# Another order at the head of the expert stage: the gather's copies shared by chunk, router steps moved, counting in 16 bits

## The chip, the cores and the metric

The kernel runs on one core of a Trainium2 chip. The metric is the device time in microseconds (us) of one execution, as the median of several runs; less is better.

## The reference

Two blocks follow each other on 256 tokens of 2048 channels, all in f32. The change lies in the last part of the first block, the mixture of experts:

```python
p_group = softmax(h @ router_group)            # 4 groups
pg_top, g_idx = top_k(p_group, 1)
logits_e = (h @ router_expert).reshape(b, s, 4, 4)
sel = einsum('bsg,bsge->bse', one_hot(g_idx), logits_e)
top_vals, top_idx = top_k(sel, 2)
combine = sum(one_hot(g_idx * 4 + top_idx) * (pg_top * softmax(top_vals)))
for e in range(16):
    hid = silu(h @ w_gate[e]) * (h @ w_up[e])
    y = y + combine[..., e] * (hid @ w_down[e])
```

Ahead of it stand a pooling and a recurrent mixer and an attention on a memory; behind it a second block of two layers (input projections `z0`, `z1`, output projections `mix0`, `mix1`) and a final norm.

## The kernel before, in words

Every engine has its own instruction list, written by hand, with semaphores between them. Weights stream from memory in blocks of 128x2048 f32 (1 MB) in one fixed order (`STREAM`, line 104): the input projection, ..., the memory attention's output projection `wo` (16 blocks), `moe` (192 blocks), then the second block. The sync engine issues them in that order; each goes to one of eight rooms (`raw_rooms`, line 125), four always there and four that are open only for a part of the experts' blocks, and waits until VectorE has given the room up (`load`, line 459). Where a room is used for the first time it waits for what lay there before: the eighth, from block 11 on, lies on the untransposed rows and waits for the eight steps of `rows_lo`.

A product of f32 weights is made of three f16 products. ScalarE turns a block into its high part (`split`, line 630, recorded as L642), VectorE makes the low part from block and high part (L1285) and frees the room, and TensorE multiplies (high x high, low x high, high x low). For the experts two pairs of f16 blocks are held: ScalarE starts on block b when TensorE has finished block b - 4 (lines 634 and 635). A step n of the experts is the two blocks 2n and 2n + 1, called parts 0 and 1; blocks 0 to 15 (steps 0 to 7) are the gate weights of the first expert of each group, 16 to 31 the up weights, and so on; 64 steps of gate and up are followed by 32 of down.

Tokens are sorted by group ahead of the experts. The head does this:

- `pair` (line 2479) makes router logits and turns the tokens; VectorE picks each token's group (`first_max`, line 1786); TensorE counts the tokens of each group with five f32 products (lines 2517 to 2521); VectorE makes the token norm's inverse root (`inverse_root`, line 1801), then each token's place in 14 linked steps from the count (lines 1805 to 1818), and two f16 placement matrices (`place_h`, line 1821). TensorE does 14 spare matmuls meanwhile (line 2611), which nothing reads.
- ScalarE makes f16 rows `rows_hi` (line 943, in four quarters of two instructions), VectorE their low parts `rows_lo` (line 1761).
- `gather(c)` (TensorE, line 2523) makes the sorted transposed chunk c of 16, its high part from `rows_hi` and its low part from `rows_lo`, two matmuls of 448 columns each, in PSUM. ScalarE copies the high part of every chunk (`gather_hi`, line 972), VectorE the low part (`gather_lo`, line 1856). Chunks 0 and 1 are gathered ahead of step 0; in steps 0 to 6 each block gathers one more chunk behind its first six matmuls: `gather(2n + 2 + part)`. Block b needs both copies of chunk b.
- The rest of the router stands in VectorE's list between splits: `groups_left` in step 0, `best_two` in step 2, `place_rows` (the wide f32 placements that return the tokens) in steps 3 and 4, `combine` in step 5 (lines 1915 to 1923). ScalarE does their two pairs of exps in steps 2 and 4 (lines 1028 to 1037), the first with a table load.
- In step 7 TensorE transposes the wide placements and multiplies them with the combine weights (`turn_places`, line 2536, matmuls L2543 and L2550), behind the first six matmuls of block 14. It waits for the copies of all 16 chunks, both wide placements and `combine`. ScalarE copies them (`place_turned`), VectorE reads the weights (`weigh`, line 1860, between its wait for block 15 and split 19); the first up block waits for that. At the end of a gate pass ScalarE makes four SiLUs (`silu`, line 982) ahead of its next split.

In the order of the lists: ScalarE does `rows_hi` 0 to 3, splits 2 and 3, `gather_hi` 0 and 1, then per part a `gather_hi` and the split of block 2n + 4 + part. VectorE does the placement, `rows_lo(0)`, the owner steps (which group has the spare slots, lines 1824 to 1826, read by TensorE as registers), `gather_lo` 0 and 1, `rows_lo(1)`, splits 2 and 3, `rows_lo` 2 and 3, and then the same kind of parts.

Of the kernel before, what the change touches and what calls it, by code (L numbers as in the profile page):

```python
# [124 lines left out]
def raw_rooms():  # L125
# [3 lines left out]
    for b in range(total):  # L129
        j = b - first  # L130
        open_ = list(range(RAW))
        if 0 <= j < n:
            open_ += [4] * (j >= 6) + [5] * (7 <= j < 126) + [6] * (j >= 7) + [7] * (11 <= j < 150)
        r = min(open_, key=lambda r: last[r])
        uses[r], last[r] = uses[r] + 1, b
        rooms.append((r, uses[r]))
# [60 lines left out]
def build(nc, A, table, const_at, columns, router, out):  # L197
    ctx = ExitStack()
    with ctx:
# [64 lines left out]
        one_h = sb("one_h", [P, 1], F16)  # L264
        ada_hi = sb("ada_hi", [P, ADA_N], F16)
# [30 lines left out]
        LO_AT = {"ga": 0, "weight": KC, "t": KC + 1, "y": KC + 1 + 4 * TILES}  # L296
# [156 lines left out]
        def _(sp):  # L453
# [5 lines left out]
            def load(ph, j, src):  # L459
# [5 lines left out]
                elif r in (5, 6):  # L465
                    done(sp, "wo", 15)
                elif r == 7:
                    sp.wait_ge(S("rows_lo"), 8)
# [150 lines left out]
        def _(act):  # L619
# [306 lines left out]
            act.activation(SM[:, 40:41], eps[:, :], ACT.Sqrt)  # L926

# [39 lines left out]
            for q in range(1, 4):  # L967
                rows_hi(q)
            split("moe", 2)
            split("moe", 3)  # L970

            def gather_hi(c):
                act.wait_ge(S("moe_mm"), MM_AT["ga"] + c + 1)
                act.activation(xs_hi[:, c, :], gather_bank(c, 0), ACT.Copy).then_inc(S("moe_hi"), 1)  # L974
# [32 lines left out]
            gather_hi(1)  # L1007
            for n in range(MOE_STEPS):
                f, last = n // 8, n % 8 == 7
                for part in range(2):  # L1010
                    ending = last and part == 1
                    if ending and n < MOE_STEPS - 1:
# [3 lines left out]
                    if n == 7 and part == 0:  # L1016
                        place_turned()
# [10 lines left out]
                    if n == 2 and part == 1:  # L1028
# [205 lines left out]
        def _(dve):  # L1234
# [526 lines left out]
            def rows_lo(q):  # L1761
                dve.wait_ge(S("rows_hi"), 2 * q + 2)
                for a in range(TT):
                    dve.scalar_tensor_tensor(h_rows_lo[:, a, 512 * q:512 * q + 512], raw_rows[:, a, 512 * q:512 * q + 512], r_inv[:, a:a + 1],
                                             h_rows_hi[:, a, 512 * q:512 * q + 512], ALU.mult, ALU.subtract).then_inc(S("rows_lo"), 1)
# [9 lines left out]
            mx, shift, ssm, pg, eq, gsel = v2(40, 1), v2(48, 4), v2(56, 1), v2(58, 1), v2(60, 4), v2(68, 4)  # L1775
# [46 lines left out]
            rows_lo(0)  # L1822
# [33 lines left out]
            def gather_lo(c):  # L1856
                dve.wait_ge(S("moe_mm"), MM_AT["ga"] + c + 1)
                dve.tensor_copy(xs_lo[:, c, :], gather_bank(c, 1)).then_inc(S("moe_lo"), 1)  # L1858
# [28 lines left out]
            gather_lo(1)  # L1887
            rows_lo(1)
            split("moe", 2)
            split("moe", 3)  # L1890
            rows_lo(2)
            rows_lo(3)
            for n in range(MOE_STEPS):
                f, last = n // 8, n % 8 == 7
                for part in range(2):
                    ending = last and part == 1
                    if ending and n < MOE_STEPS - 1:
# [3 lines left out]
                    if n == 7 and part == 1:  # L1901
                        weigh()
# [12 lines left out]
                    if part == 1:  # L1915
                        if n == 0:
                            groups_left()
                        if n == 2:
# [3 lines left out]
                        if n in (3, 4):  # L1922
                            place_rows(n - 3)
# [276 lines left out]
        def _(pe):  # L2200
# [313 lines left out]
            gsel = RT[:, 68:76]  # L2514
            pe.wait_ge(S("r_dve"), 2)
            counted = MB[:, 0, 0:12]
            pe.matmul(counted[:, 0:4], const("upper"), gsel[:, 0:4], start=True, stop=True, skip_group_check=True)
            pe.matmul(counted[:, 4:8], const("upper"), gsel[:, 4:8], start=False, stop=False, skip_group_check=True)
            pe.matmul(counted[:, 4:8], ones[:, :], gsel[:, 0:4], start=False, stop=True, skip_group_check=True)
# [453 lines left out]
```

## Time and profile before

| what | value |
|---|---|
| median of three runs | 2107.47 us (2106.94 to 2107.79) |
| profiled execution, its own time | 2106.58 us |
| its span in the trace | 2104.8 us |
| TensorE busy | 2051.7 us (97%) |
| VectorE busy | 1748.3 us (83%) |
| ScalarE busy | 1195.1 us (57%) |
| bytes read and written | 593.25 MB, 282 GB/s over the span |

The own time holds the span and a little around it. Times in rows are microseconds from the start of the span unless marked ns; a matmul's end is modelled, so a busy TensorE is not one at its peak. PE is TensorE, PEld its weight loads, DVE VectorE, ACT ScalarE, SP the sync engine that issues the transfers. In brackets stands how long the engine was idle ahead of an instruction and what ended that. PEclk is the clock that TensorE was granted: 1.00 is 2.4 GHz, 0.50 is 1.2 GHz.

### The profile page before, as it was taken

The numbers are of one execution on the slowest core, as the hardware profiler recorded it, in microseconds if no ns is written. First come the engines' busy times: TensorE is split into PE (matmuls) and PEld (weight loads), VectorE is DVE, ScalarE is ACT, GpSimd is POOL, SyncE is SP. The second block draws the span as 40 slices with busy tenths as digits, with TensorE's granted clock in tenths as the row PEclk, the third lists the DMA queues.
The fourth block names the chain that finished last, engine by engine and source line by source line (L and its number), as shares of the span: only waits on it lengthen the run. The fifth ranks groups of instructions, "written<-read, shape, count | busy, mean of one in ns | idle before, by whom it ended". The sixth has DMA issues, their size and how long they took to land.

```text
span 2104.8 us, 42665 instructions
## 1 busy us (share of the span) xinstructions
PE 2051.7 (97%) x19032; PEld 1655.8 (79%) x19032; DVE 1748.3 (83%) x1660; ACT 1195.1 (57%) x1069; POOL 41.3 (2%) x40
## 2 busy tenths in 40 slices
PE   8999999999999999999999999999999999999998
PEld 7889888888889946555555568888888788888887
DVE  7885787988887798999999998999568789995655
ACT  5554644444434577887878864356554443565543
POOL 0002300000000000000000000000000000000000
PEclk9999999999999999999999999999999999999999
DMA  7854487788888878999999977874458778744552
GB/s 299 319 200 161 167 318 266 285 314 319 312 321 308 299 282 341 420 421 420 421 420 414 405 296 288 296 257 161 143 178 302 281 298 301 252 166 142 180 200 101
DMA packets 95718, 593.25 MB, mean 282 GB/s; under 512 B 10664, under 2 KB 10824, under 8 KB 36784
## 3 DMA queue, kind: packets, MB, share of 16 engines
q1 hardware_dynamic: 94912, 583.73, 74.0%
q0 software_dynamic: 624, 6.80, 0.8%
q8 instruction: 150, 2.46, 0.5%
q14 instruction: 32, 0.26, 0.0%
HBM read 588.39 MB, written 2.10 MB: 281 GB/s over the span
## 4 chain that ended last, share of the span: by engine, by line
PE 66%; DVE 17%; DMA 11%; ACT 3%; issue 3%; SPq 0%; DVEq 0%; POOL 0%; ACTq 0%; POOLq 0%
PE GB L2220 50%; DVE w_lo L1285 6%; DMA W<-w_ada 4%; PE GB L2646 4%; DVE W L1285 4%; PE MB L2646 3%; DMA Z<-w_ada 2%; ACT w_hi L642 2%; DMA raw<-w_down 2%; DVE W L1256 1%; DVE Z L1256 1%; DMA raw<-w_gate 1%; DMA raw<-w_up 1%; DMA Z<-w_up 1%; PE MB L2818 1%
## 5 line engine op out<-in xcount | busy, mean ns | idle before, releaser
L642 ACT ACTIVATE w_hi<-raw 128x2048 f16<-128x2048 f32 x294 | 561.2, 1910 | 710.4 <-PE GB L2220 687.8
L1285 DVE SCALAR_TENSOR_TENSOR w_lo<-raw,w_hi 128x2048 f16<-128x2048 f32 x294 | 674.1, 2294 | 245.9 <-ACT w_hi L642 244.8
L2220 PE MATMUL GB<-H,w_hi 128*128 128x256 f16 x4352 | 717.4, 273 | 18.2 <-DVE w_lo L1285 12.2
L2220 PE MATMUL GB<-H,w_lo 128*128 128x256 f16 x2176 | 593.2, 273 | 0.0
L2220 PEld LDWEIGHTS GB<-H,w_hi 128*128 128x128 f16 x4352 | 421.4, 98 | 84.0 <-DVE w_lo L1285 16.6
L2220 PEld LDWEIGHTS GB<-H,w_lo 128*128 128x128 f16 x2176 | 213.0, 98 | 24.7
L2220 PE MATMUL GB<-w_hi,H 128*128 128x256 f16 x1280 | 210.8, 273 | 0.9 <-DVE w_lo L1285 0.9
L1256 DVE SCALAR_TENSOR_TENSOR W<-W,SM 128x1024 f32<-128x1024 f32 x120 | 153.8, 1282 | 36.1 <-DMA W<-w_ada 32.8
L2220 PE MATMUL GB<-w_lo,H 128*128 128x256 f16 x640 | 174.4, 273 | 0.0
L2220 PE MATMUL GB<-Z,w_hi 128*128 128x256 f16 x1024 | 170.0, 274 | 3.6 <-DVE w_lo L1285 3.6
L2220 PE MATMUL GB<-W,w_hi 128*128 128x256 f16 x1024 | 168.0, 273 | 2.1 <-DVE w_lo L1285 2.1
L1285 DVE SCALAR_TENSOR_TENSOR W<-raw,W 128x2048 f16<-128x2048 f32 x68 | 154.4, 2286 | 3.4 <-ACT W L642 3.2
L642 ACT ACTIVATE W<-raw 128x2048 f16<-128x2048 f32 x68 | 129.6, 1912 | 30.4 <-PE GB L2646 8.1
L2220 PE MATMUL GB<-Z,w_lo 128*128 128x256 f16 x512 | 140.3, 274 | 0.0
L2220 PE MATMUL GB<-W,w_lo 128*128 128x256 f16 x512 | 139.6, 273 | 0.0
L2220 PEld LDWEIGHTS GB<-w_hi,H 128*128 128x128 f16 x1280 | 124.6, 98 | 17.4 <-DVE w_lo L1285 1.8
L2220 PEld LDWEIGHTS GB<-Z,w_hi 128*128 128x128 f16 x1024 | 100.3, 98 | 16.7 <-DVE w_lo L1285 4.5
L2220 PEld LDWEIGHTS GB<-W,w_hi 128*128 128x128 f16 x1024 | 99.9, 98 | 14.1 <-DVE w_lo L1285 2.6
L1988 DVE SCALAR_TENSOR_TENSOR Y<-Y,PC 128x256 f32<-128x256 f32 x240 | 99.6, 478 | 0.0
L2646 PE MATMUL MB<-W,Z 128*64 (+1 forms) x864 | 85.9, 353 | 3.5 <-DVE W L1285 2.0
L2646 PE MATMUL GB<-W,Z 128*64 (+1 forms) x864 | 86.5, 353 | 2.0 <-ACT Z L974 1.7
L2646 PE MATMUL GB<-w_hi,Z 128*64 (+1 forms) x576 | 84.8, 359 | 2.6 <-DVE Z L1858 1.5
(485 smaller groups left out, 2806.9 us busy)
## 6 DMA issues: line engine op xcount, KB each, us to landing
raw<-w_in SPq DMA_DIRECT2D x144, 1024.0 KB, 5.0
W<-w_ada SPq DMA_DIRECT2D x128, 512.0 KB, 5.6
raw<-w_out SPq DMA_DIRECT2D x48, 1024.0 KB, 5.2
raw<-w_down SPq DMA_DIRECT2D x41, 1024.0 KB, 10.7
raw<-w_gate SPq DMA_DIRECT2D x34, 1024.0 KB, 10.2
raw<-w_up SPq DMA_DIRECT2D x32, 1024.0 KB, 11.9
Z<-w_ada SPq DMA_DIRECT2D x64, 512.0 KB, 6.0
raw<-xattn_wk SPq DMA_DIRECT2D x16, 1024.0 KB, 5.2
```

The costliest lines, as they stand in the source:

```text
L642: act.activation(w, raw_at[r], ACT.Copy, scale=W_SCALE).then_inc(hi_done, 1)
L1256: dve.scalar_tensor_tensor(sums, w, SM[:, 24 + k:25 + k], sums, ALU.mult, ALU.add).then_inc(ada_used[n % 2], 1)
L1285: dve.scalar_tensor_tensor(lo, raw_at[r], W_SCALE, hi, ALU.mult, ALU.subtract).then_inc(raw_taken[r], 1)
L1988: dve.scalar_tensor_tensor(ca[:, c, :], CU[:, c, k // 4:k // 4 + T], col("conv_w_2", l * TAPS * 4 + k), ca[:, c, :], ALU.mult, ALU.add).th ...
L2220: last = pe.matmul(o, a, m, start=first, stop=end and w_part is lo, skip_group_check=True)
L2646: ins = pe.matmul(o_bank(j, k)[r:r + SLOT], x[:, c0 + c, at_:at_ + SLOT], v, start=kh == 0 and c == 0 and part == 0, stop=kh == 7 and c == ...
L2818: ins = pe.matmul(banks[:, n // 2, n % 2 * T:n % 2 * T + T], w[:, k, n * P:n * P + P], x[:, k, :], start=n % 2 == 0 and k == 0, stop=k == ...
```

## The change

- Odd chunks: ScalarE copies both parts, VectorE only the low parts of even chunks; the semaphore counts follow.
- ScalarE's list: only quarters 0 and 1 of the high rows ahead of the first copies, quarter 2, split 2 and quarter 3 behind them, split 3 in step 0. VectorE's list: `rows_lo(0)` in two halves of 256 columns, split 2, then split 3 and quarters 2 and 3 of the low rows in steps 0 and 1.
- `gather` waits for just the rows that it reads; TensorE waits for the owner behind chunk 1 instead of ahead of it.
- The count is done with f16 operands (`gsel` in f16, and two f16 tables that ScalarE makes early in `wo`); 9 spare matmuls instead of 14.
- Moved: `groups_left` from step 0 to 2, `best_two` from 2 to 3, `place_rows` from 3 and 4 to 4 and 6, the first exps from 2 to 3; `turn_places` from behind the first six matmuls of block 14 to behind all 24; ScalarE's `place_turned` from part 0 to part 1 of step 7, ahead of its wait for block 15, and VectorE's `weigh` ahead of that wait.
- The eighth room opens at block 13 instead of 11 and waits for ten steps of `rows_lo`.

```diff
@@ -130,7 +130,7 @@
-            open_ += [4] * (j >= 6) + [5] * (7 <= j < 126) + [6] * (j >= 7) + [7] * (11 <= j < 150)
+            open_ += [4] * (j >= 6) + [5] * (7 <= j < 126) + [6] * (j >= 7) + [7] * (13 <= j < 150)
@@ -262,6 +262,8 @@
+        ones_h = sb("ones_h", [P, P], F16)
+        upper_h = sb("upper_h", [P, P], F16)
@@ -293,7 +295,7 @@
-        LO_AT = {"ga": 0, "weight": KC, "t": KC + 1, "y": KC + 1 + 4 * TILES}
+        LO_AT = {"ga": 0, "weight": KC // 2, "t": KC // 2 + 1, "y": KC // 2 + 1 + 4 * TILES}
@@ -465,7 +467,7 @@
-                    sp.wait_ge(S("rows_lo"), 8)
+                    sp.wait_ge(S("rows_lo"), 10)
...
             def load_ada(n):
@@ -924,6 +926,9 @@
+            act.wait_ge(S("consts"), 16)
+            act.activation(ones_h[:, :], ones[:, :], ACT.Copy)
+            act.activation(upper_h[:, :], const("upper"), ACT.Copy)
...
             def pair_squares(p, ph="wo"):
@@ -964,13 +969,12 @@
-            for q in range(1, 4):
-                rows_hi(q)
-            split("moe", 2)
-            split("moe", 3)
+            rows_hi(1)
...
             def gather_hi(c):
...
+                if c % 2:
+                    act.activation(xs_lo[:, c, :], gather_bank(c, 1), ACT.Copy)
...
             def place_turned():
@@ -1005,16 +1009,21 @@
             gather_hi(0)
             gather_hi(1)
+            rows_hi(2)
+            split("moe", 2)
+            rows_hi(3)
             for n in range(MOE_STEPS):
...
                     ending = last and part == 1
+                    if n == 7 and part == 1:
+                        place_turned()
...
                     if n < 7:
...
-                    if n == 7 and part == 0:
-                        place_turned()
+                    if n == 0 and part == 0:
+                        split("moe", 3)
@@ -1025,7 +1034,7 @@
-                    if n == 2 and part == 1:
+                    if n == 3 and part == 1:
@@ -1758,11 +1767,12 @@
-            def rows_lo(q):
+            def rows_lo(q, n0=0, n1=512):
...
+                d = slice(512 * q + n0, 512 * q + n1)
...
-                    dve.scalar_tensor_tensor(h_rows_lo[:, a, 512 * q:512 * q + 512], raw_rows[:, a, 512 * q:512 * q + 512], r_inv[:, a:a + 1],
-                                             h_rows_hi[:, a, 512 * q:512 * q + 512], ALU.mult, ALU.subtract).then_inc(S("rows_lo"), 1)
+                    dve.scalar_tensor_tensor(h_rows_lo[:, a, d], raw_rows[:, a, d], r_inv[:, a:a + 1], h_rows_hi[:, a, d],
+                                             ALU.mult, ALU.subtract).then_inc(S("rows_lo"), 1)
...
             def v2(a, n):
@@ -1772,7 +1782,8 @@
-            mx, shift, ssm, pg, eq, gsel = v2(40, 1), v2(48, 4), v2(56, 1), v2(58, 1), v2(60, 4), v2(68, 4)
+            gsel_h = RT[:, 68:72].bitcast(F16)
+            mx, shift, ssm, pg, eq, gsel = v2(40, 1), v2(48, 4), v2(56, 1), v2(58, 1), v2(60, 4), gsel_h.rearrange("p (t n) -> p t n", t=2)
@@ -1819,7 +1830,7 @@
-            rows_lo(0)
+            rows_lo(0, 0, T)
@@ -1854,8 +1865,9 @@
             def place_rows(t):
...
             def gather_lo(c):
-                dve.wait_ge(S("moe_mm"), MM_AT["ga"] + c + 1)
-                dve.tensor_copy(xs_lo[:, c, :], gather_bank(c, 1)).then_inc(S("moe_lo"), 1)
+                if c % 2 == 0:
+                    dve.wait_ge(S("moe_mm"), MM_AT["ga"] + c + 1)
+                    dve.tensor_copy(xs_lo[:, c, :], gather_bank(c, 1)).then_inc(S("moe_lo"), 1)
...
             def weigh():
@@ -1885,21 +1897,23 @@
             gather_lo(0)
             gather_lo(1)
+            rows_lo(0, T, 2 * T)
...
-            split("moe", 3)
-            rows_lo(2)
-            rows_lo(3)
             for n in range(MOE_STEPS):
...
                     ending = last and part == 1
+                    if n == 7 and part == 1:
+                        weigh()
...
                     if n < 7:
...
-                    if n == 7 and part == 1:
-                        weigh()
+                    if n == 0 and part == 0:
+                        split("moe", 3)
+                    if (n, part) in ((0, 1), (1, 0)):
+                        rows_lo(2 + n)
@@ -1913,14 +1927,14 @@
                     if part == 1:
-                        if n == 0:
+                        if n == 2:
...
-                        if n == 2:
+                        if n == 3:
...
-                        if n in (3, 4):
-                            place_rows(n - 3)
+                        if n in (4, 6):
+                            place_rows(n // 2 - 2)
@@ -2511,31 +2525,33 @@
-            gsel = RT[:, 68:76]
+            gsel = RT[:, 68:72].bitcast(F16)
...
-            pe.matmul(counted[:, 0:4], const("upper"), gsel[:, 0:4], start=True, stop=True, skip_group_check=True)
-            pe.matmul(counted[:, 4:8], const("upper"), gsel[:, 4:8], start=False, stop=False, skip_group_check=True)
-            pe.matmul(counted[:, 4:8], ones[:, :], gsel[:, 0:4], start=False, stop=True, skip_group_check=True)
-            pe.matmul(counted[:, 8:12], ones[:, :], gsel[:, 0:4], start=False, stop=False, skip_group_check=True)
-            pe.matmul(counted[:, 8:12], ones[:, :], gsel[:, 4:8], start=False, stop=True, skip_group_check=True).then_inc(S("r_pe"), 1)
+            pe.matmul(counted[:, 0:4], upper_h[:, :], gsel[:, 0:4], start=True, stop=True, skip_group_check=True)
+            pe.matmul(counted[:, 4:8], upper_h[:, :], gsel[:, 4:8], start=False, stop=False, skip_group_check=True)
+            pe.matmul(counted[:, 4:8], ones_h[:, :], gsel[:, 0:4], start=False, stop=True, skip_group_check=True)
+            pe.matmul(counted[:, 8:12], ones_h[:, :], gsel[:, 0:4], start=False, stop=False, skip_group_check=True)
+            pe.matmul(counted[:, 8:12], ones_h[:, :], gsel[:, 4:8], start=False, stop=True, skip_group_check=True).then_inc(S("r_pe"), 1)
...
             def gather(c):
-                if c == 1:
-                    pe.wait_ge(S("owner"), 1)
...
-                    pe.wait_ge(S("moe_lo"), LO_AT["ga"] + c - 1)
-                if c % 4 == 0:
-                    pe.wait_ge(S("rows_lo"), c // 2 + 2)
+                    pe.wait_ge(S("moe_lo"), LO_AT["ga"] + c // 2)
+                if c == 2:
+                    pe.wait_ge(S("rows_lo"), 4)
+                if c and c % 4 == 0:
+                    pe.wait_ge(S("rows_lo"), c // 2 + 4)
...
+                    if c == 0:
+                        pe.wait_ge(*((S("rows_lo"), 2) if low else (S("rows_hi"), 2)))
...
             def turn_places():
...
-                pe.wait_ge(S("moe_lo"), LO_AT["ga"] + KC)
+                pe.wait_ge(S("moe_lo"), LO_AT["ga"] + KC // 2)
@@ -2608,12 +2624,13 @@
-            spare(14, GB[:, 3, 0:P])
+            spare(9, GB[:, 3, 0:P])
...
             gather(0)
             gather(1)
+            pe.wait_ge(S("owner"), 1)
...
             for n in range(MOE_STEPS):
@@ -2629,7 +2646,7 @@
-                        pe.wait_ge(S("moe_lo"), LO_AT["ga"] + 2 * n + c + 1)
+                        pe.wait_ge(S("moe_lo"), LO_AT["ga"] + n + 1)
@@ -2652,7 +2669,7 @@
                         if n < 7 and k == 0:
...
-                        if n == 7 and c == 0 and k == 0:
+                        if n == 7 and c == 0 and k == TILES - 1:
```

## Rows read from the trace of the kernel before

**Rows 1.** The chain of waits from 715 to 900 us: start us, us, what.

```profile
750.23 0.86 PE MB L2533 x4
751.10 2.39 PE GB L2646 x24
...
789.72 1.70 issue
791.42 1.28 PE MB L2543 x10
792.71 2.13 PE MB L2550 x20
```

**Rows 2.** Stretches: us, PE, PEld, DVE, ACT, POOL busy, PEclk, DMA share, GB/s.

```profile
741.00:794.00 53.00, 49.35 (x422) 24.94 (x423) 51.57 (x66) 36.94 (x38) 0.00 (x0) 1.00 0.84 311
794.00:802.00 8.00, 6.64 (x52) 3.85 (x53) 2.38 (x2) 4.54 (x5) 0.00 (x0) 0.79 0.48 176
...
810.00:1195.00 385.00, 380.35 (x3894) 222.84 (x3892) 371.29 (x200) 315.36 (x201) 0.00 (x0) 1.00 1.01 418
```

**Rows 3.** Timeline of the DMA queue, 717 to 905 us: start, us, engine, line.

```profile
793.97 8.05 SPq L469 DMA_DIRECT2D raw<-w_up  x2
...
806.64 0.33 SPq L469 DMA_DIRECT2D Z<-w_up  x1
808.84 2.53 SPq L469 DMA_DIRECT2D raw<-w_up  x2
```

**Rows 4.** Timeline of ScalarE and TensorE at the end of step 7.

```profile
800.65 1.85 ACT L985 ACTIVATE Z<-GB 128x512 f32<-128x512 f32 x4
...
801.89 1.46 PE L2646 MATMUL MB<-W,Z 128*64 x11 [1.36 <-DVE RT L1862]
...
802.36 1.93 ACT L642 ACTIVATE w_hi<-Z 128x2048 f16<-128x2048 f32 x1
```

**Rows 5.** Timeline of TensorE and VectorE ahead of the experts.

```profile
732.00 6.06 PE L2246 MATMUL GB<-ones 128*128 128x128 f32 x28
...
732.17 0.16 DVE L1805 TENSOR_SCALAR RT<-MB 128x4 f32<-128x4 f32 x1 [0.76 <-PE MB L2521]
...
734.93 0.82 DVE L1821 TENSOR_SCALAR Z<-W,RT 128x448 f16<-128x448 f32 x2
```

**Rows 6.** Groups of VectorE by line and shape, 741 to 794 us.

```profile
L1858 DVE CAST Z<-MB 128x448 f16<-128x448 f32 x14 | 8.6, 618 | 0.0
...
L1764 DVE SCALAR_TENSOR_TENSOR H<-Z,SM,H 128x512 f16<-128x512 f32 x5 | 3.5, 743 | 0.0
```

**Rows 7.** Timeline of ScalarE and TensorE, first and fourth block.

```profile
740.50 0.95 ACT L974 ACTIVATE Z<-MB 128x448 f16<-128x448 f32 x2
...
741.23 0.84 PE L2646 MATMUL GB<-W,Z 128*64 x6 [1.66 <-ACT Z L974]
...
755.93 0.81 PE L2646 MATMUL GB<-W,Z 128*64 x6
```

**Rows 8.** Timeline of ScalarE: output projection, and the router's first exp.

```profile
625.46 1.91 ACT L642 ACTIVATE w_hi<-raw 128x2048 f16<-128x2048 f32 x1 [4.49 <-PE GB L2220]
...
761.81 1.28 ACT L1031 ACT_TABLE_LOAD   x1
...
763.10 0.48 ACT L1031 ACTIVATE RT<-RT,SM 128x4 f32<-128x4 f32 x2
```

**Rows 9.** Stretches as in Rows 2, and one line of TensorE's timeline.

```profile
730.50:731.00 0.50, 0.50 (x6) 0.50 (x5) 0.36 (x4) 0.46 (x1) 0.00 (x0) 0.82 0.93 393
...
737.50:738.00 0.50, 0.50 (x5) 0.48 (x5) 0.05 (x1) 0.50 (x1) 0.00 (x0) 0.85 0.00 0
...
274.00:277.00 3.00, 3.00 (x17) 2.15 (x15) 3.00 (x3) 1.50 (x1) 0.61 (x1) 0.52 0.87 281
...
796.00:799.00 3.00, 3.00 (x20) 1.65 (x18) 0.00 (x0) 1.57 (x1) 0.00 (x0) 0.50 0.67 284
...
273.41 0.61 PE L2220 MATMUL GB<-Z,w_hi 128*128 128x256 f16 x2 [2.05 <-DVE w_lo L1285]
```

## The prediction

> **What bounds the kernel now.** I read the chain of waits first. From 741 us to 794 us it goes by turns through VectorE's splits and gather copies and TensorE's blocks, a block in two pieces: 0.86 us of gather and 2.39 us of expert product; at 789.72 it stands 1.70 us before the placement transposes [rows 1]. Next the busy times of that stretch, the eight gather steps: VectorE 51.6 of 53.0 us, TensorE 49.4, ScalarE 36.9, DMA 0.84 [rows 2]. VectorE and TensorE bound it together and ScalarE has room. Then what stands behind it: from 810 to 1195 us the DMA engines are full, at 418 GB/s, while TensorE still does its blocks [rows 2]. A weight block of 1.05 MB takes 2.5 us there, TensorE's product 2.4. So the stage ends a fixed number of bytes after the moment at which the DMA queue becomes full for good. The issues show that moment: 793.97 and about 801.7 (two in one row), 806.64, 808.84, and on at that pace [rows 3]. Each waits for VectorE's split eight blocks earlier. Giving the issue of each block b the value "time minus 2.5 b", the one at 806.64, released by the split of block 19, is latest (801.7 lies 2.4 us lower, 808.84 lies 0.3 lower). What that split gains, the kernel gains; what only TensorE gains there, it does not.
>
> Why is that split so late? When TensorE has ended block 15, ScalarE does four SiLUs (800.65, 1.85 us) and block 19 (802.36, 1.93), then VectorE its part, until the issue at 806.64 [rows 3, 4]. TensorE ended at 801.89 - 1.36 = 800.53 [rows 4]: block 19 is released 6.1 us after block 15 ends, before and after the change.
>
> **The change, part by part.**
>
> *Counting in 16 bits, and the start.* VectorE idles 0.76 us for the f32 counting products and goes on at 732.17; the expert products in f16 take 0.10 us each (2.39 for 24), so five take about 0.5 [rows 1, 5]. That gains between 0 and 0.76; I take 0.70, as VectorE's own steps before then set the time. The placement is ready at 735.05 instead of 735.75 [rows 5]. Low rows of 256 columns instead of 512: the row is 0.74 us for 512, the new ones between half of that and all of it; I take 0.40 [rows 6]. Two end at 735.9, the owner steps at 736.5 (three at 0.2; fourteen such linked steps fill 732.17 to 734.93). Gather 0's low part follows at 735.95, its copies at 736.5, TensorE's first expert block at 737.15 against 741.23, where it waited 1.66 us for ScalarE's copy [rows 7]. Nine spare matmuls instead of 14 are free if the clock is: 14 take 6.06 us, nine 3.9, from 730.9 to 734.8, ahead of the placement [rows 5]. Making the f16 tables costs ScalarE two copies of 128x128 early in the output projection, at most the 0.95 us of two wider copies [rows 7]; near there ScalarE idled 4.49 us ahead of a split [rows 8]: I take nothing, and 1 us without that cover.
>
> *VectorE's load.* Eight copies of 448 columns go to ScalarE: 0.62 us each, 0.53 of pitch behind another instruction, 4.2 us in all [rows 6]. ScalarE pays 0.53 for each: two splits and three copies are 5.4 us of TensorE's 6.5 for two blocks: hidden.
>
> *Does VectorE start its splits earlier?* No. ScalarE: copy 0 from 736.5, chunk 1's two parts (0.95, as the pair in [rows 7]) to 738.25, two high rows (1.25), block 2 (1.9): 741.4, where VectorE began at about 741.5 before. What follows decides: split 2.2 (the pace of [rows 3]), copy 0.55, wait 0.8 for ScalarE's block 3 (it has two high rows and a copy in front of it), two splits 4.4, low rows 1.35, split 2.2, copy 0.6: chunk 4 is ready at 753.5. TensorE has done blocks 0 to 3 by 751.0 (3.25 us each, waits of 0.6 at block 2 and 0.2 at block 3) and idles 2.5 us. Block 4 began at 755.93 before [rows 7]: gain 2.4.
>
> *Steps 2 to 6.* Ten blocks of 3.25 bring TensorE to 786.05. VectorE's even copies, with groups-left, best-two and combine (6, 12 and 9 linked steps, 1.1, 2.3 and 1.7 us) and the two wide placements (0.46 each; two of 448 columns take 0.82 [rows 5]) in their new places, are ready at 759.8, 765.8, 773.05, 778.4 and 785.1; TensorE wants them at 760.05, 766.55, 773.05, 779.55 and 786.05. That is just covered: with VectorE 1 us later, nearly all of it would show. Block 14 began at about 788.95 before (its first six matmuls end at 789.72 [rows 1]): gain 2.9. ScalarE's first exp with its table load moves from step 2 to step 3, ahead of block 11, then ready at 769.8 for VectorE at 770.25. The load is 1.28 us and the exp starts right behind it, 763.10 after 761.81 [rows 8]. The Trainium skill ("ScalarE: Activation LUTs", What ACT_TABLE_LOAD costs) adds a drain of about 1.4 us to every switch. By that rule block 11 would come 0.9 us late and the gain be 0.9 less. The trace disagrees, so it has no chance of its own; the 0.9 us lies within the +-1 us that I leave to every case.
>
> *Step 7.* The transposes move behind all of block 14 and wait for the last copies, the second wide placement (787.7) and combine. Block 14 ends at 788.45, so the 1.70 us wait [rows 1] goes: gain 1.7. Meanwhile ScalarE splits block 18. The weights' read-out moves ahead of a wait, and TensorE's 1.36 us for it go [rows 4]; no gain, as block 19's split is later anyway. The 3.41 us of transposes and combine product stay [rows 1]. So does, I assume, the half clock behind them (0.50 from 796 to 799 [rows 9]; 42 matmuls took 5.7 us, 4.2 at full clock): its cause, twenty narrow f32 products, is the same.
>
> *Order of rooms.* The eighth room opens at block 13, not 11, after ten low rows (754.8), not eight. The DMA queue is in order, but block 14 would wait until 757.0 anyway, and block 13 is wanted at 773. Nothing. POOL's queue isn't passed.
>
> *The clock at the start.* The granted clock is half from about 730.8 to 737.6 [rows 9]. The gathers now stand from 735.1 to 737.1, inside it. Eight matmuls of 1.6 us at full clock take up to 3.2; chunk 1 is ready 1.1 us later, and ScalarE's chain and VectorE's with it: 1.1 lost, bounds 0 and 1.1.
>
> Sum: -2.9 - 1.7 + 1.1 = -3.5 us. The profiled execution took 2106.58 (a span of 2104.8 and 1.8 around it): 2103.1. The median is 0.9 above it: 2103.97, say 2104.0.
>
> **Rivals.**
> A. *The clock stays up*: back ahead of the gathers, and undisturbed by the gap at 751. For it: the gap of 1.66 us ahead of the first block [rows 7] left the clock at 1.00 [rows 2]. Gain 4.6: 2102.9. With step 7's fall gone too, 1.5 more: 2101.4.
> B. *The clock falls in the gap at 751.* After an idle time of 2.05 us at 273.41 it was 0.52 over the next 3 us [rows 9]. A like fall cost 1.5 in step 7, and TensorE has no slack from there: gain 3.1: 2104.4. If the gathers are late as well the gap shrinks, so both losses rarely come whole.
> C. *DMA hides it.* If the queue were full before step 7, nothing would be gained: 2107.5. Against it: 0.48 busy from 794 to 802 [rows 2].
> D. *Slower: the half clock holds through the first blocks.* With fewer spare matmuls and gaps among the gathers, TensorE does not come back. Half of such a time is lost; the 2.5 us gap and the gain of 4.6 must go first, so it decides from about 14 us on. From 735 to 760 it would lose 12.5, 5.4 more than those: 2112.9. Against it: the half clock at the start ended after 6.8 us, under plain spare matmuls [rows 9]. The Trainium skill ("TensorE: Matmul & The Clock Gate", the clock gate) calls the slow clock the default that only activity lifts, which is D's premise.
>
> **Numbers.** A measurement of this kernel can tell about 0.2% from no change, 4.2 us, so faster means below 2103.3. The main case (late gathers) has 0.35, A 0.30, B 0.20, C 0.10, D 0.05; rounding gives each +-1 us. Faster: 0.27 of A, 0.12 of the main case, 0.03 of B: 0.42. Slower: D and 0.01 of C: 0.06. Same: 0.52. The range reaches from A with step 7's fall gone too (2101.4), less 0.6 for rounding, 2100.8, to just short of C, 2107.3.
>
> **What would show it.** First expert block at 737 to 738.5; a TensorE gap of 1.5 to 2.5 us ahead of block 4, ended by a VectorE copy; block 4 at 753 to 755; no wait before the transposes; block 15 ended at 794 to 797.5; the issue now at 806.64 3 to 6 us earlier, and the DMA full from there. I am wrong if ScalarE's copies end TensorE's waits in steps 2 to 6, if block 4 starts after 756, or if the issue moves and the end of the experts doesn't.

## The result and the profile after

The kernel after took 2099.24 us (median of ten runs, 2095.54 to 2102.26), the kernel before 2107.70 in the same comparison (ten runs, 2103.69 to 2110.46). The ratio is 0.9961, 95% interval 0.9952 to 0.9970: 8.2 us less, 6.3 to 10.1. The forecast was 2104.0 with a range of 2100.8 to 2107.3, a gain of 3.5: right in sign, too small. Measured once more in the experiments, the same kernel gained 4.8 us (ratio 0.9977, 2.1 to 7.8). The profiled execution took 2100.27, with a span of 2097.9.

The two executions did not reach the head at the same time, which is chance. So everything in the head is measured from one event in both: the start of VectorE's copy of the router logits (128x40), 728.74 us before and 727.03 after. Times of before in the prediction are 1.71 higher for that reason alone.

The chain of waits after (start us, us, what), beside [rows 1]:

```profile
751.81 0.84 PE GB L2663 x6
752.65 0.86 PE MB L2549 x4
753.51 2.39 PE GB L2663 x24
...
786.81 1.24 PE MB L2559 x10
788.05 2.13 PE MB L2566 x20
790.18 2.39 PE GB L2663 x24
792.57 36.32 PE MB L2663 x384
```

From block 4 on the chain is TensorE alone, with no VectorE piece and no wait ahead of the transposes (L2559), and block 15 takes 2.39 us for its 24 products behind them. Block 15 ends 792.57 - 727.03 = 65.54 us behind the router copy; before it was 800.53 - 728.74 = 71.79 [rows 4]. The head gained 6.25.

The same stretches as in [rows 2] (us, busy time of PE, PEld, DVE, ACT, POOL, granted clock, DMA share, GB/s):

```profile
741.00:794.00 53.00, 51.52 (x456) 26.97 (x454) 48.34 (x60) 44.81 (x49) 0.00 (x0) 1.00 0.92 342
794.00:802.00 8.00, 8.00 (x90) 4.83 (x88) 5.64 (x3) 7.90 (x7) 0.00 (x0) 1.00 0.52 184
800.00:1180.00 380.00, 374.39 (x3818) 214.32 (x3814) 368.67 (x199) 308.19 (x191) 0.00 (x0) 1.00 1.01 417
```

VectorE fell from 51.6 to 48.3 us of the 53, ScalarE rose from 36.9 to 44.8, and the clock of 794 to 802 us is 1.00, not 0.79. From 800 the DMA engines are full, at 417 GB/s.

The sync engine's issues, beside [rows 3]:

```profile
788.97 12.23 SPq L471 DMA_DIRECT2D raw<-w_up  x4
803.08 0.33 SPq L471 DMA_DIRECT2D Z<-w_up  x1
```

The four of the first row are blocks 25 to 28; the last was issued at 788.97 + 12.23 - 0.33 = 800.87, where before it was 808.84. From the router copy it is 73.84 us instead of 80.10: the 6.25 of the head arrived whole in the DMA queue.

TensorE's timeline at the start of the head, beside [rows 7], with VectorE's last step for the owner:

```profile
733.50 0.55 PE L2549 MATMUL MB<-Z,H 128*128 128x448 f16 x2 [1.24 <-DVE Z L1832]
734.29 1.31 PE L2549 MATMUL MB<-Z,H 128*128 128x448 f16 x6 [0.24 <-DVE H L1774]
734.54 0.17 DVE L1837 CAST OWNER<-RT 128x3 int32<-128x3 f32 x1
737.13 0.84 PE L2663 MATMUL GB<-W,Z 128*64 x6 [1.53 <-ACT Z L978]
```

The gathers ran at full clock: 0.22 us for one of 448 columns.

### The profile page after: what moved, and what is told of

The parts are those of the page before. It is cut to its first block, busy times and chain, and to the rows that moved or that the text cites. A ratio compares the mean times of both kernels' runs of the same rounds, so it can differ in the third digit from the quotient of the medians.

```text
span 2097.9 us, 42639 instructions
## 1 busy us (share of the span) xinstructions
PE 2045.2 (97%) x19017; PEld 1644.3 (78%) x19017; DVE 1744.9 (83%) x1654; ACT 1197.2 (57%) x1079; POOL 41.3 (2%) x40
## 3 DMA queue, kind: packets, MB, share of 16 engines
q8 instruction: 149, 2.44, 0.5%
## 4 chain that ended last, share of the span: by engine, by line
PE 68%; DVE 15%; DMA 11%; ACT 3%; issue 3%; DVEq 0%; POOL 0%; ACTq 0%; POOLq 0%
PE GB L2234 51%; DVE w_lo L1294 5%; PE GB L2663 4%; PE MB L2663 3%; DMA raw<-w_up 3%; DVE W L1294 3%; DMA W<-w_ada 3%; DMA Z<-w_ada 2%; ACT w_hi L644 2%; DMA raw<-w_down 2%; DMA raw<-w_gate 1%; DVE W L1265 1%; DVE Z L1265 1%; PE MB L2835 1%; PE MB L2458 0%
## 5 line engine op out<-in xcount | busy, mean ns | idle before, releaser
L644 ACT ACTIVATE w_hi<-raw 128x2048 f16<-128x2048 f32 x308 | 588.2, 1910 | 708.8 <-PE GB L2234 685.7
L1294 DVE SCALAR_TENSOR_TENSOR w_lo<-raw,w_hi 128x2048 f16<-128x2048 f32 x308 | 706.1, 2294 | 255.7 <-ACT w_hi L644 254.4
L1294 DVE SCALAR_TENSOR_TENSOR W<-raw,W 128x2048 f16<-128x2048 f32 x54 | 123.2, 2286 | 2.7 <-ACT W L644 2.5
L644 ACT ACTIVATE W<-raw 128x2048 f16<-128x2048 f32 x54 | 103.0, 1911 | 22.3 <-DMA raw<-w_down 6.4
L1265 DVE SCALAR_TENSOR_TENSOR Z<-Z,SM 128x1024 f32<-128x1024 f32 x60 | 76.9, 1281 | 12.0 <-DMA Z<-w_ada 11.6
```

Of the source, the lines that this page charges most:

```text
L644: act.activation(w, raw_at[r], ACT.Copy, scale=W_SCALE).then_inc(hi_done, 1)
L1265: dve.scalar_tensor_tensor(sums, w, SM[:, 24 + k:25 + k], sums, ALU.mult, ALU.add).then_inc(ada_used[n % 2], 1)
L1294: dve.scalar_tensor_tensor(lo, raw_at[r], W_SCALE, hi, ALU.mult, ALU.subtract).then_inc(raw_taken[r], 1)
```

## The experiments

In three groups. "Behind the copy" is always measured from the start of the 128x40 router copy of that trace.

**The whole change and its parts.** First both kernels once more, with no edit.

> The kernel before once more, for a second look at its clock. Theory H (the head carries the result, its half clocks belong to the order of work): the granted clock is again about 0.5 from 731 to 737 us and about 0.5 from 796 to 799, block 15 ends 67 to 70 us behind the last router VectorE copy (L1784), as in the first trace (728.74, 800.53: 71.8). Rival C (the half clocks are chance): at least one of the two is missing in this trace, and block 15 ends 1 to 3 us earlier against that copy. The time is within 1.5 us of the kernel before in either case.

> The kernel after once more. Theory H: 6 to 8 us below the kernel before, block 15 ends about 65.5 us behind the router's VectorE copy (792.57 - 727.03 in the first trace), clock 1.00 in the gathers and in step 7. Rival C (clock by chance): the half clock shows in one of the two places, block 15 ends 66.5 to 68 us behind the copy, and the time is 4.5 to 6.5 below the kernel before.

The kernel before: ratio 1.0003 (0.9989 to 1.0018); half clock at the start and in step 7 again, block 15 ends 71.5 us behind the copy (the 67 to 70 of the expectation did not fit the 71.8 that it names). The fourth issue came at 80.78, 0.67 later than in the first trace though block 15 ended 0.26 earlier. In the old order ScalarE splits block 18 only when the transposes and block 14 are over, and the table load of its first SiLU comes behind that split: here from 798.78 to 800.06, while block 15 had ended at 799.02. So at the issue the kernel after is ahead by 6.3 us of one trace of before and by 6.9 of the other.

The kernel after: 0.9977 (0.9963 to 0.9990), 4.8 us less, under theory H's 6 to 8, although its clock is as H said. Its chain of waits:

```profile
734.77 0.21 DVE RT L1795
...
759.55 0.84 PE GB L2663 x6
...
797.92 2.39 PE GB L2663 x24
800.31 36.32 PE MB L2663 x384
```

Block 4 starts 24.78 us behind the copy and block 15 ends 65.54 behind it, both equal to the first trace to 0.01 us, although the copy itself came 7.7 us later. The head is reproducible; what comes ahead of it and behind it is what scatters.

The low copies back on VectorE, everything else as after:

```diff
-                if c % 2:
-                    act.activation(xs_lo[:, c, :], gather_bank(c, 1), ACT.Copy)
...
-                if c % 2 == 0:
-                    dve.wait_ge(S("moe_mm"), MM_AT["ga"] + c + 1)
+                dve.wait_ge(S("moe_mm"), MM_AT["ga"] + c + 1)
```

> The eight low copies of the odd chunks go back to VectorE, 0.53 to 0.62 us each. Theory H (VectorE's load in the eight steps decides, and what is lost there arrives whole at the end): VectorE's splits fall 4.2 us behind over the head; about 1 us of it stands ahead of the gap in front of block 4, the rest shows as waits ahead of blocks 6 to 14. Block 15 ends 3 to 4.5 us later than in same_after, the time is 3 to 4.5 us above it. Rival O (the order of lists at the start did it, VectorE has room behind it): under 1.5 us. Rival D (what the head gains is hidden by the DMA queue): block 15 later, the time not.

0.9994 (0.9982 to 1.0006), so the gain is all but gone. Block 15 ends 70.86 us behind the copy (5.3 more). From 749 us to the transposes the chain runs through VectorE's splits and gather copies, TensorE idles 0.84 us ahead of the transposes, and half clock follows. The last rows of the chain:

```profile
795.75 1.28 PE MB L2556 x10
797.03 2.59 PE MB L2563 x20
799.62 4.62 PE GB L2660 x23
```

The transposes start 62.37 us behind the copy, 2.6 later than after (59.78): that is VectorE's load, a little under theory H's 3 to 4.5. The other 2.7 us are the clock's: the narrow products and block 15 take 7.21 us instead of 4.52.

The transposes back at their old place:

```diff
-                        if n == 7 and c == 0 and k == TILES - 1:
+                        if n == 7 and c == 0 and k == 0:
                             turn_places()
```

(with `place_turned` and `weigh` as before).

> The placement transposes stand again behind the first six matmuls of block 14, with ScalarE's copies and VectorE's read-out where they were. Theory H: TensorE waits again ahead of the transposes, for the second wide placement and the copies of chunk 15: 1 to 2 us, and if the half clock behind them belongs to that wait, another 1 to 1.5 us: block 15 ends 1.5 to 3.5 us later than in same_after and the time goes up by as much. Rival: the wait is not there (VectorE, now lighter, is early): within 0.7 us of same_after, and the clock stays at 1.00.

0.9999 (0.9984 to 1.0013). TensorE idled 1.26 us ahead of the transposes, then half clock, which held through most of the 42 products behind them; block 15 ends 70.12 behind the copy, 4.6 more: 1.3 for the wait and 3.3 for the clock.

The old order of the lists, whole quarters of low rows, the eighth room from block 11:

```diff
             pair_rows(7)
-            rows_hi(1)
+            for q in range(1, 4):
+                rows_hi(q)
+            split("moe", 2)
+            split("moe", 3)
```

(and the same on VectorE and in the gather's waits).

> The old order of the lists at the start of the head (all high rows and splits 2 and 3 ahead of the copies, whole quarters of low rows, the eighth room from block 11), with the shared copies, the moved router steps and the 16-bit count kept. Theory W (the walk of both VectorE lists): the first expert block starts 3 to 4 us later, but block 4, which VectorE's splits set, only 0.3 to 1.5 us later, and block 15 and the time the same 0.3 to 1.5. Rival O (the early start of TensorE is what the head gains): block 15 and the time 3 to 4 us later, as the first expert block.

0.9976 (0.9966 to 0.9986). The first expert block starts 12.5 us behind the copy (10.1 after), then TensorE never waits again and block 15 ends at 67.63, 2.1 later. The chain of waits at the first block:

```profile
739.05 1.49 PE GB L2657 x6
740.54 1.58 PE MB L2543 x4
742.12 2.39 PE GB L2657 x24
```

Behind a wait of 3.40 us the first six products and the gather ran at half clock: 1.49 and 1.58 us, where they take 0.84 and 0.86 else. That is 1.4 of the 2.1. Without it block 15 would end about 0.7 later, inside theory W's 0.3 to 1.5. As it ran, both theories missed the number: the start was late enough that TensorE's own 16 blocks became the bound, and the clock's loss showed whole.

Now each part alone, on the kernel before.

> The kernel before, with only the step-7 part: transposes behind all of block 14, the copies of the turned placements and the read-out of the weights moved as in the change. Theory I: VectorE is loaded as before, blocks 4 to 14 start as before, and the 1.70 us of idle time ahead of the transposes go, and the half clock with them: block 15 ends 68.5 to 69 us behind the router's copy, the time is 2.5 to 3.3 us below the kernel before. Rival P (the prediction: only the wait goes, the half clock stays): 70 to 70.3, 1.2 to 1.8 us below. Rival V (VectorE is late for the last wide steps, so the wait only moves behind block 14): over 71, no gain.

> The kernel before, with only the copies of the odd chunks' low parts on ScalarE (4.2 us less for VectorE in eight steps). Theory H: VectorE gains 1.2 us ahead of block 4 and is ahead of TensorE from about block 6 on, and TensorE's 3.25 us a block decides: block 15 ends 70 to 71 us behind the router's copy, as the wait ahead of the transposes (combine and the second wide placement come no later than before) shrinks or stays and the half clock stays; the time is 0.7 to 1.8 us below the kernel before. Rival O (VectorE's load comes through whole): 67.5 us, 4 us below.

Step 7 alone: 0.9975 (0.9962 to 0.9987); shared copies alone: 0.9979 (0.9967 to 0.9990). The step-7 part, chain of waits:

```profile
789.68 4.01 PE GB L2646 x42
793.77 1.28 PE MB L2543 x10
795.05 2.13 PE MB L2550 x20
797.18 4.06 PE GB L2646 x23
```

No idle time ahead of the transposes, but 4.06 us for 23 products where after has 2.39 for 24. The stretch behind them shows why, with the clock at 0.52:

```profile
797.00:800.00 3.00, 3.00 (x16) 1.38 (x17) 1.58 (x2) 1.25 (x1) 0.00 (x0) 0.52 0.89 317
```

The half clock stayed. Block 15 ends 69.94 behind the copy, just short of the 70 to 70.3 of rival P, the prediction's own sum. The copies alone end at 69.99. They too took the 1.70 us wait away, and had the half clock. So the two parts remove the same wait: each alone brings 1.8 to 1.9 us of the head, and either one undone brings a wait back (0.84 and 1.26 us). The parts don't add up.

Last, what made the half clock? Four spare matmuls in the wait of the kernel before:

```diff
             def turn_places():
+                spare(4, MB[:, 1, 0:P])
```

> The kernel before, with four spare f32 matmuls (about 1.6 us at full clock) ahead of the waits of the placement transposes, where TensorE idled 1.70 us. Nothing else changes. Theory I (the half clock behind the transposes comes after an idle time ahead of them: it showed in the five traces with 0.84 to 1.71 us of idle time there, and in none of the six without): the clock stays at 1.00 through step 7, the idle time is under 0.3 us, block 15 ends about 70 us behind the router's copy instead of 71.5 to 71.8, the time is about 1.5 us below the kernel before. Rival N (the twenty narrow f32 products bring it, as the prediction assumed): the clock falls to 0.50 in step 7 as before, 71.5 to 71.8, no gain.

0.9988 (0.9977 to 0.9999). TensorE's timeline:

```profile
793.54 1.28 PE L2544 MATMUL MB<-CT,W 128*128 128x128 f32 x10 [0.61 <-issue]
```

Still 0.61 us idle, and half clock from 797.8: block 15 at 71.8. Theory I got no support, as 0.61 us were left; together with the step-7 part it fell. So I asked whether chance decides, with two more traces of each single part:

> The step-7 part alone, a second look. Theory F (where no idle time stands ahead of the transposes, 3.4 us of them and of the narrow products bring the half clock in some executions only; with 0.6 us or more of idle time ahead of them nearly always): the clock stays at 1.00 in step 7 in at least two of these four traces, and block 15 then ends 68.2 to 68.4 us behind the router's copy (69.9 with the half clock, as in the first trace). Rival G (it belongs to the order of work, whatever the execution): half clock in all four, 69.9.

> The same, a third look: by theory F the half clock is there or not, as chance has it, and block 15 ends 69.9 or 68.3 us behind the router's copy; by rival G it is there, 69.9.

> The shared copies alone, a second look. Theory F: no idle time ahead of the transposes (there was none in the first trace), so the half clock comes in some executions only; without it block 15 ends 68.3 us behind the router's copy (70.0 with it). Rival G: half clock again, 70.0.

> The same, a third look: 68.3 or 70.0 by theory F, 70.0 by rival G.

Half clock in all four; block 15 at 69.95, 69.90, 69.86 and 69.54 us behind the copy. Theory F failed here and rival G held for these two kernels. But the last two kernels speak against G as a property of step 7 alone, as their step 7 is that of the kernel after.

**The start of the head.** Without spare matmuls, and with the f32 count and 14 spares:

```diff
-            spare(9, GB[:, 3, 0:P])
```

> The kernel after without its nine spare matmuls: TensorE idles about 4.8 us ahead of the first gather. Theory S (the chain at the start goes through VectorE and ScalarE, and TensorE waits again ahead of block 4): the gathers and perhaps blocks 0 and 1 run at half clock, the gap ahead of block 4 shrinks from 1.5 us to under 0.5, and block 15 ends 65.5 to 66.5 us behind the router's copy (65.54 in four traces); the time is within 1 us of the kernel after. Rival D of the prediction (TensorE does not come back to full clock for several blocks): 68 to 71 us, 3 to 5 us above the kernel after.

```diff
-            gsel = RT[:, 68:72].bitcast(F16)
+            gsel = RT[:, 68:76]
...
-            spare(9, GB[:, 3, 0:P])
+            spare(14, GB[:, 3, 0:P])
```

> The kernel after with the f32 count and 14 spare matmuls. The walk: VectorE gets the count 0.5 to 0.76 us later, everything up to block 4 shifts by that, and block 15 ends 66.0 to 66.3 us behind the router's copy; the time is 0.5 to 0.8 us above the kernel after, which the timed runs cannot resolve. Rival (ScalarE's square root or the placement's other inputs decide): 65.5.

Without spares (0.9974, 0.9956 to 0.9991), TensorE's timeline:

```profile
734.03 3.21 PE L2549 MATMUL MB<-Z,H 128*128 128x448 f16 x8 [4.22 <-DVE Z L1832]
737.69 1.05 PE L2662 MATMUL GB<-W,Z 128*64 x6 [0.45 <-issue]
...
753.45 0.84 PE L2662 MATMUL GB<-W,Z 128*64 x6 [2.35 <-DVE Z L1870]
```

The eight gathers take 3.21 us at half clock; block 4 starts 753.45 - 727.57 = 25.88 us behind the copy, 1.10 later than after. Its gap is 2.35, not under 0.5 as I had expected: the late gathers delay ScalarE's and VectorE's chain, and TensorE only waits longer. Block 15 ended at 67.92, past theory S's 66.5. Rival D did not come: from 738 to 790 us the granted clock was 1.00.

The f32 count (0.9976, 0.9958 to 0.9994), chain of waits:

```profile
729.73 5.12 PE GB L2256 x28
734.85 1.53 PE MB L2545 x8
...
752.58 0.84 PE GB L2659 x6
...
788.82 2.13 PE MB L2562 x20
790.95 3.96 PE GB L2659 x24
```

and VectorE's first step behind the count:

```profile
729.77 0.16 DVE L1812 TENSOR_SCALAR RT<-MB 128x4 f32<-128x4 f32 x1 [1.21 <-PE MB L2531]
```

The 14 spare matmuls, at half clock, end 8.97 us behind the copy, and the gathers directly behind them; after, the low part of chunk 0 began at 7.26. Block 4 starts 26.70 behind the copy, 1.9 late instead of the 0.5 to 0.8 of the walk. Of the 1.9, 1.05 lie on VectorE: it idled 1.21 us for the count, and its placement began 6.65 us behind the copy instead of 5.60. The other 0.9 are the spares, which ended later than the rows that the gathers need. And both kernels, with the kernel after's step 7 and no idle time in it, had half clock behind the transposes: 3.96 us for the 24 products of block 15 here, 3.67 without spares, 2.39 after. Block 15 ends at 69.03 and 67.92: 65.54 + 1.92 + 1.57 and 65.54 + 1.10 + 1.28.

**What carries the end.** One more copy of ScalarE ahead of split 19; five spare matmuls on TensorE just behind block 15; and the SiLUs out of split 19's way, in two forms (all four behind splits 19 to 22, as the third diff shows, or the first left where it was and three behind splits 19 to 21):

```diff
                     if n == 7 and part == 1:
+                        act.activation(h_rows_hi[:, 0, :].rearrange("p (m n) -> p m n", n=P), ones[:, None, :].broadcast_to([P, 16, P]), ACT.Copy)
```

> ScalarE does one more copy of 2048 elements, 1.9 us, ahead of split 19, into rows that nothing reads any more. Theory R: the fourth issue of the row of four comes 1.9 us later behind the end of block 15, the distance to the last awaited w_down transfer stays at 374 to 375 us, the time is 1.9 us above the kernel after (1.2 to 2.5). Rival T: the distance shrinks by 1.9, the time stays (within 0.4).

```diff
                             bank_ready(n, k)
+                            if n == 8 and k == 3:
+                                spare(5, MB[:, 3, 0:P])
```

> Five spare f32 matmuls stand ahead of the last quarter of block 16, 1.1 to 2 us of TensorE's time directly behind the point from which the queue is full. Theory R: split 20 waits for block 16 and is late by under 0.5 us; the time is at most 0.5 us above the kernel after. Rival T: TensorE carries, 1.1 to 2 us.

```diff
                         split("moe", 2 * n + 4 + part)
+                    if 15 <= 2 * n + part < 19:
+                        silu(0, 2 * n + part - 15)
```

> ScalarE's four SiLUs behind block 15 (1.9 us) no longer stand ahead of split 19: one stands behind each of the splits 19 to 22. Theory R (the release of block 19's room, from which the DMA queue is full, carries the end; TensorE has slack there): the fourth transfer of the row of four that begins near the end of block 15 is issued 1.4 to 1.9 us earlier behind the end of block 15 than in the kernel after (8.3 us there, 800.87 against 792.57), the distance from that issue to the last awaited transfer of w_down (375 us in five of six traces so far) stays, and the time is 1.3 to 1.9 us below the kernel after, 7 to 9 below the kernel before. Rival T (TensorE's blocks carry, the queue only follows): the issue is earlier, the distance grows by as much, the time is within 0.4 us of the kernel after.

> As the run with the four SiLUs spread behind splits 19 to 22, but the first SiLU stays ahead of split 19, so that its table load (1.28 us) stands again in ScalarE's idle time ahead of the end of block 15; the other three stand behind splits 19, 20 and 21. Theory R: the fourth issue comes 7.0 us behind the end of block 15 (8.3 in the kernel after, 8.1 in the spread one, where the load stood between splits 19 and 20), the distance to the last awaited w_down transfer stays at 374 to 375 us, and the time is 1.3 us below the kernel after. Rival T: the issue is earlier, the distance grows by as much, the time does not move.

The rows for the late split (x4 are blocks 25 to 28 again, the fourth at 791.67 + 14.03 - 0.33 = 805.37):

```profile
791.67 14.03 SPq L471 DMA_DIRECT2D raw<-w_up  x4
```

And for TensorE late, from its chain of waits:

```profile
795.84 1.94 PE MB L2665 x18
797.78 1.31 PE MB L2260 x10
```

| kernel | block 15 behind the copy | fourth issue behind block 15 | issue to last awaited w_down | ratio to before (95%) |
|---|---|---|---|---|
| after | 65.54 | 8.30 | 375.0 | 0.9961 (0.9952 to 0.9970) |
| after, again | 65.54 | 8.30 | 374.2 | 0.9977 (0.9963 to 0.9990) |
| split 19 late | 65.56 | 10.08 | 374.8 | 0.9984 (0.9973 to 0.9994) |
| TensorE late | 65.54 | 8.31 | none in the chain | 0.9965 (0.9951 to 0.9978) |
| SiLUs spread | 65.57 | 8.09 | 374.5 | 0.9965 (0.9951 to 0.9978) |
| one SiLU first | 68.21 | 7.07 | 375.0 | 0.9960 (0.9946 to 0.9974) |

Theory R: what is late by 1.8 us at the issue is late by 1.8 at the other end of the expert stage, 375 us on. In the 18 traces in which the chain holds such a transfer behind the experts' start, that distance was 374.1 to 375.5 us (the first trace of before waits for another transfer, 379.9 us on, and is not counted; the run with TensorE late has none). TensorE's five spare products cost 1.31 us and nothing at the issue. The times agree in direction (3.4 and 7.4 us below before by the ratios, in one comparison), though their intervals overlap a little.

The spread SiLUs did not bring what either theory said of the issue. ScalarE's timeline:

```profile
793.38 1.91 ACT L644 ACTIVATE w_hi<-raw 128x2048 f16<-128x2048 f32 x1 [2.63 <-PE GB L2665]
795.31 1.28 ACT L989 ACT_TABLE_LOAD   x1
796.60 0.60 ACT L989 ACTIVATE Z<-GB 128x512 f32<-128x512 f32 x1
797.09 1.90 ACT L644 ACTIVATE W<-raw 128x2048 f16<-128x2048 f32 x1
```

Split 19 starts at once, but the SiLU's table load, which lay in an idle time before, now stands between splits 19 and 20, and split 20 is as late as ever. With one SiLU kept ahead, so that the load is hidden again, the fourth issue came 1.2 us earlier behind block 15 (792.59 + 11.00 - 0.33 = 803.26, against 796.19), as expected:

```profile
792.59 11.00 SPq L471 DMA_DIRECT2D raw<-w_up  x4
```

The timed gain over the kernel after is not resolved; in its trace the gathers happened to run at half clock (3.19 us, block 4 at 25.87, the price of the run without spares again), and half clock came once more behind the gap of 2.38 us ahead of block 4, for 1.6 us more: the prediction's rival B, here in one of nine traces with a gap of 1.45 to 2.38 us in that place. It is a candidate, not a proven better kernel.

## Why the prediction was too small

- **What bounds the stage**: right, and the firmest result. The fourth issue moved with the end of block 15, 8.3 us behind it, and up to 9.3 where the SiLU's table load came late (no run with an edit between the two counted), and the end of the experts moved with the issue.
- **First expert block**: said 737.15 in before's time, was 737.13 + 1.71 = 738.84. Missed by 1.7 us without cost, as block 4 waits for VectorE. The walk let it start right behind the copies. It started 2.42 us behind the end of VectorE's last owner step (734.71), and 2.44 behind it with the f32 count (734.61, 737.05), where both were 1.05 later; without spares the gathers ended 1.10 later, but the block still started at 10.12 us. TensorE reads the owner as registers there, and the prediction had no term for that. This is read from the traces; no run changed it alone.
- **Block 4**: said 753.5, was 751.81 + 1.71 = 753.52, ended by a VectorE copy, gap 1.48. Right.
- **Steps 2 to 6**: VectorE's even copies end at 757.93, 763.99, 771.19, 776.58 and 783.53, with 1.71 added 759.6, 765.7, 772.9, 778.3 and 785.2; said were 759.8, 765.8, 773.05, 778.4 and 785.1. TensorE did not wait. Right.
- **Wait ahead of the transposes gone, 1.7**: right. That the shared copies alone remove it too was not foreseen.
- **Step 7's half clock stays**: this step failed. It was kept in both kernels with the words "its cause, twenty narrow f32 products, is the same". In the kernel after it did not come in either trace, nor in the five others that keep its step 7 and nine spares and have no idle time ahead of the transposes; worth about 1.5 us.
- **Gathers at half clock, 1.1 lost**: this step failed too, though its size was exact. Where it happened (no spares; one SiLU first) block 4 was 1.10 and 1.09 us late. In both traces of the kernel after it did not happen: the half clock lay over the count and the spares (728.0 to 731.4, and 735.7 to 739.1) and was over before the gathers. I had carried its place over from the one trace of before [rows 9].
- The sum: 3.5 + 1.1 + 1.5 = 6.1, against 6.25 in the traces. That was the prediction's own rival A "with step 7's fall gone too", 2101.4. The 8.2 of the first comparison is 2.0 above the 6.25, the 4.8 of the second 1.4 below. In one comparison ten or more executions of one kernel scatter over 7 to 14 us: the way from the fourth issue to the end of the span was 1292.5 to 1299.7 us over all traces, and the router copy came between 725.9 and 734.8. The forecast took no such scatter into its range.
- **16-bit count, 0.70**: about right between the first two traces, where the placement began 6.19 us behind the copy before and 5.60 after, 0.59. But one trace did not fix it: with the f16 count it began at 5.59 to 5.63 in ten traces, with the f32 count at 5.63 to 7.32 in ten. And "nine spare matmuls instead of 14 are free if the clock is" put at nothing what cost 0.9 us in the run with 14, as the clock was half.
- The table load of 1.28 us without a further drain was right: the exps moved and nothing waited. The Trainium skill ("ScalarE: Activation LUTs", What ACT_TABLE_LOAD costs) adds about 1.4 us; here too the SiLU began at 796.60, right behind the load that began at 795.31.

What stays open: why the half clock comes in step 7. It came in 5 of 5 traces with 0.61 to 1.71 us of idle time ahead of the transposes, and in 8 of 15 without. Neither the idle time nor the place of the transposes nor the narrow products alone decide. The single parts' timed gains (5.3 and 4.4 us by the ratios) are also larger than the 1.5 to 1.9 that their traces explain, against intervals of about 2.5 to either side.

## What to carry to other kernels

Look for the release from which a queue is full for good; a gain counts if it moves that release, and 1.31 us more on TensorE right behind it moved nothing here. Two edits that shorten the same wait must be costed together, not summed. And a loss from a clock that falls needs a chance of its own in each place, from more than one trace: taking its place and size from one execution of the old kernel missed 2.6 us of 6.1 here.

## What the runs showed of the hardware

The half clock is no fixed companion of an instruction order. The same 2.05 to 2.06 us of TensorE idle time, at 273 to 279 us, stood in all twenty traces; the clock fell right behind it in twelve (0.52 over three microseconds in the first trace of before [rows 9]). Of the two traces of after it fell in one, of the three of the step-7 part alone in two. And in step 7 the same instructions ran at 1.00 in one kernel and at 0.50 in another that differed from it only some 55 us earlier, in the spare matmuls.

A table load that an engine's wait had hidden becomes visible when the work around it moves: 1.28 us, most of what the spread SiLUs were to gain, and 1.0 us of it in the second trace of the kernel before.
